# Expert matrices as one stream of 2 MB transfers, first expert round written out

## The diff under test

The two expert matrices are put together on the host into one array `w12` of 32 experts x 6 blocks of 2 MB, in which each block holds for each of the 128 partitions 16 KB in one piece: for w1 two steps (rows of 128 k and of the next 128), for w2 two steps (four rows of 4 KB). Then

- a chunk is 2 MB (`CHUNK = 2 * SLOT`), 6 to an expert, 192 in all in place of 384; `chunks_used` still counts 1 MB steps (`STEPS`, 12), and a chunk is waited for once for its two steps;
- there are 10 places of 2 MB. To make 2 MB neighbours, `xs` is laid ahead of `r1` and the buffers of the masks ahead of `r3`. All but the first place are used to the end; the one over the masks is given up 12 chunks before the end, and `gfin` is loaded then;
- the order of the first uses and the waits ahead of them are new;
- all 32 experts of the first round are written out on SyncE and on TensorE, and the loops there are gone; ScalarE and VectorE loop as before.

```diff
-CHUNKS = 12
-ERING = 16
-PLACES = 21
+STEPS = 12
+CHUNK = 2 * SLOT
+CHUNKS = 6
+ERING = 8
+PLACES = 10
...
-        END = GROUP * CHUNKS
+        END = NE * CHUNKS
         first = [
...
+            (o_masks, END - 2 * CHUNKS),
+            (o_bias + 3 * CHUNK, END),
             (o_bias, END),
             (o_gates, END),
+            (o_bias + CHUNK, END),
+            (o_bias + 2 * CHUNK, END),
             (o_split, END),
+            (o_split + CHUNK, END),
             (o_hT, END),
+            (o_xs, END),
         ]
...
-        gain_free = 1 + max(c for c, p in enumerate(plan) if first[p[0]][0] == o_masks)
+        gain_free = 2 * (1 + max(c for c, p in enumerate(plan) if first[p[0]][0] == o_masks))
...
             def chunk(e, j, slot, loaded):
-                if j < KD:
-                    dst, src = slot, w1_k[e, :, j, :]
-                else:
-                    dst = slot.rearrange("p (k n) -> p k n", k=2)
-                    src = w2_k[e, :, 2 * (j - KD):2 * (j - KD) + 2, :]
-                sp.dma_start(dst, src).then_inc(loaded, 16)
+                sp.dma_start(slot, w12[e, j, :, :]).then_inc(loaded, 16)
             former_use = (
...
+                ((hmax_ready, 2 * NH), (piece_used, P_BA)),
+                ((low_ready, 42),),
+                ((logit_read, NH), (low_ready, 44)),
+                ((merged, 4),),
+                ((low_ready, 48),),
+                ((low_ready, 52),),
+                ((piece_used, N_PIECES),),
+                ((piece_used, N_PIECES),),
+                ((parts_done, 1),),
+                ((gather_done, 1),),
             )
             for c in range(END):
                 if c < PLACES:
-                    sp.wait_ge(*former_use[c])
+                    for signal, n in former_use[c]:
+                        sp.wait_ge(signal, n)
                 else:
-                    sp.wait_ge(chunks_used, plan[c][2] + 1)
+                    sp.wait_ge(chunks_used, 2 * plan[c][2] + 2)
...
-            with sp.Fori(1, NE // GROUP) as g:
-                load_group(0, g)
...
-                    w = loaded_chunk(u4, i * CHUNKS + k, written_out)
+                    if k % 2 == 0:
+                        pair_k = loaded_chunk(u4, own_chunk + k // 2, written_out)
+                    w = pair_k[:, (k % 2) * SLOT:(k % 2 + 1) * SLOT]
...
-                for j in range(KD, CHUNKS):
-                    w = loaded_chunk(u4, i * CHUNKS + j, written_out).rearrange("p (k n) -> p k n", k=2)
+                for j in range(KD, STEPS):
+                    if j % 2 == 0:
+                        rows4 = loaded_chunk(u4, own_chunk + j // 2, written_out).rearrange("p (k n) -> p k n", k=4)
+                    w = rows4[:, 2 * (j % 2):2 * (j % 2) + 2, :]
...
-            for i in range(GROUP):
-                expert(0, 0, i)
-            with pe.Fori(1, NE // GROUP) as g:
-                for i in range(GROUP):
-                    expert(0, g, i)
+            for e in range(NE):
+                expert(0, e // GROUP, e % GROUP)
```

More of the change, by code:

```diff
@@ L77, in hybrid_block @@
 def hybrid_block(nc, x, mix_cols, w_in, pool_w, pool_scale, w_bp, w_ba, rel_bias, w_out,
-                 ffn_norm, ffn_cols, w_router, b_router, w1, b1, w2, b2, final_norm, consts, bucket_hot, out):
+                 ffn_norm, ffn_cols, w_router, b_router, w12, b1, b2, final_norm, consts, bucket_hot, out):
     f32, f32r, i32 = mybir.dt.float32, mybir.dt.float32r, mybir.dt.int32
@@ L102, in new @@
             return at(name, off, n, dt)
-        o_xs = top[0]
-        xs = new("xs", TB * D).rearrange("p (b d) -> p b d", b=TB)
         hs = new("hs", TB * D).rearrange("p (b d) -> p b d", b=TB)
@@ L110, in hybrid_block @@
         fold = cst[:, K_FOLD:K_FOLD + NE + 1]
[L111 to L114, removed]
         gffn = new("gffn", D)
@@ L129, in hybrid_block @@
         m8 = stat[:, 40:48]
+        o_xs = top[0]
+        xs = new("xs", TB * D).rearrange("p (b d) -> p b d", b=TB)
         o1 = top[0]
@@ L160, in hybrid_block @@
         iota_r = r1[:, 7232:7296]
+        o_masks = top[0]
+        gfin = new("gfin", D)
+        keepm = new("keepm", TB * SEQ).rearrange("p (b s) -> p b s", b=TB)
+        poolw = new("poolw", 4 * P).rearrange("p (g d) -> p g d", g=4)
         o3 = top[0]
@@ L197, in hybrid_block @@
         xT = at("xT", o_hT, KD * SEQ).rearrange("p (k t) -> p k t", k=KD)
-        def ring_at(pieces):
-            return o_ring + SLOT * ((pieces // 2 - 1) % FRING)
         bank = [ctx.enter_context(nc.psum_tensor(f"bank{i}", [P, HALF], f32)) for i in range(8)]
@@ L256, in hybrid_block @@
         out_saved = sem("out_saved")
-        END = GROUP * CHUNKS
+        END = NE * CHUNKS
         first = [
+            (o_masks, END - 2 * CHUNKS),
+            (o_bias + 3 * CHUNK, END),
             (o_bias, END),
[L264 to L270, removed]
-            (o_gates, END),
[L272 to L276, removed]
+            (o_gates, END),
+            (o_bias + CHUNK, END),
+            (o_bias + 2 * CHUNK, END),
             (o_split, END),
[L278 to L281, removed]
+            (o_split + CHUNK, END),
             (o_hT, END),
-            (o_xs, END - ERING),
+            (o_xs, END),
         ]
-        assert len(first) == PLACES
-        place = [at(f"place{i}", off, SLOT) for i, (off, _) in enumerate(first)]
+        assert len(first) == PLACES and o_masks + SLOT == o3 and o_xs + SLOT == o1 and FRING == 7
+        place = [at(f"place{i}", off, CHUNK) for i, (off, _) in enumerate(first)]
         plan = [(i, 1, None) for i in range(PLACES)]
@@ L296, in hybrid_block @@
             free.append(c)
-        slots = plan[END - ERING:]
-        assert len({p[0] for p in slots}) == ERING
-        gain_free = 1 + max(c for c, p in enumerate(plan) if first[p[0]][0] == o_masks)
+        last = {}
+        for c, p in enumerate(plan):
+            if first[p[0]][1] == END:
+                last[p[0]] = c
+        slots = [plan[c] for c in sorted(last.values())[:ERING]]
+        assert all(c <= END - ERING + n for n, c in enumerate(sorted(last.values())[:ERING]))
+        gain_free = 2 * (1 + max(c for c, p in enumerate(plan) if first[p[0]][0] == o_masks))
         block = ctx.enter_context(nc.Block())
         w_in_k = w_in.rearrange("(k p) n -> p k n", p=P)
-        w1_k = w1.rearrange("e (k p) n -> e p k n", p=P)
-        w2_k = w2.rearrange("e (k p) n -> e p k n", p=P)
         def piece_cols(t, n):
@@ L343, in chunk @@
             def chunk(e, j, slot, loaded):
-                if j < KD:
-                    dst, src = slot, w1_k[e, :, j, :]
-                else:
-                    dst = slot.rearrange("p (k n) -> p k n", k=2)
-                    src = w2_k[e, :, 2 * (j - KD):2 * (j - KD) + 2, :]
-                sp.dma_start(dst, src).then_inc(loaded, 16)
-            former_use = (
[L353 to L373, removed]
+                sp.dma_start(slot, w12[e, j, :, :]).then_inc(loaded, 16)
+            former_use = (
+                ((hmax_ready, 2 * NH), (piece_used, P_BA)),
[8 more added lines that the diff above has]
+                ((gather_done, 1),),
             )
@@ L384, in load_group @@
                     i = slots[c % ERING][0]
-                    sp.wait_ge(chunks_used, (r * NE + g * GROUP) * CHUNKS + c - ERING + 1)
+                    sp.wait_ge(chunks_used, (r * NE + g * GROUP) * STEPS + 2 * (c - ERING + 1))
                     chunk(g * GROUP + c // CHUNKS, c % CHUNKS, place[i], chunk_loaded[i])
-            with sp.Fori(1, NE // GROUP) as g:
-                load_group(0, g)
             sp.wait_ge(count_ready, 1)
@@ L661, in experts_round @@
                         nc.scalar.activation(actT, GA[:, :], ACT.Copy).then_inc(actT_ready, 1)
-                        a.wait_ge(chunks_used, u * CHUNKS + CHUNKS)
+                        a.wait_ge(chunks_used, u * STEPS + STEPS)
                         own = slice((i % 2) * SLOTS, (i % 2 + 1) * SLOTS)
@@ L967, in experts_round @@
                             make_picks(e + 2)
-                        v.wait_ge(chunks_used, u * CHUNKS + KD)
+                        v.wait_ge(chunks_used, u * STEPS + KD)
                         nc.vector.tensor_scalar(gclip, GA[:, :], LIMIT, None, ALU.min).then_inc(gclip_ready, 1)
@@ L978, in experts_round @@
                         make_sel(e + 1)
-                        v.wait_ge(chunks_used, u * CHUNKS + CHUNKS)
+                        v.wait_ge(chunks_used, u * STEPS + STEPS)
                         own = slice((i % 2) * SLOTS, (i % 2 + 1) * SLOTS)
@@ L1269, in loaded_chunk @@
                 else:
-                    pe.wait_ge(chunk_loaded[i], u4 * (16 * TURNS) + 16 * (loads + c // ERING + 1 - TURNS))
+                    pe.wait_ge(chunk_loaded[i], (u4 - NE // GROUP) * (16 * TURNS) + 16 * (loads + c // ERING + 1))
                 return place[i]
@@ L1278, in expert @@
                 own = slice((i % 2) * SLOTS, (i % 2 + 1) * SLOTS)
```

(13 more changed lines are left out.)

## What the kernel has to compute

```
for e in range(N_EXPERTS):                     # 32
    gu = hf @ w1[e] + b1[e]                    # 1024 x 2048
    g_ = minimum(gu[:, :D_FF], 7);  u_ = clip(gu[:, D_FF:], -7, 7)
    act = g_ * sigmoid(1.702 * g_) * (u_ + 1)
    out = out + combine[:, e:e+1] * (act @ w2[e] + b2[e])   # 1024 x 1024
```

## Baseline

| | |
|---|---|
| median of 3 runs | 1141.2 us |
| the profiled execution | 1140.6 us |
| its span, first to last instruction | 1138.8 us |
| TensorE busy | 1073.6 us, 94% of the span |
| VectorE, ScalarE busy | 23%, 18% |
| granted TensorE clock | 0.999 of full speed |
| read from HBM | 435.5 million bytes, 384 GB/s over the span |

### Its profile

How to read it: one execution, slowest core, us unless ns; L and a number is a source line. 1 busy time by engine, 2 the same in 40 slices (tenths; PEclk the granted TensorE clock), 3 DMA queues, 4 the chain that set the end, 5 groups by cost and what they waited for, 6 DMA issues and landing times.

```text
span 1138.8 us, 13512 instructions
## 1 busy us (share of the span) xinstructions
PE 1073.6 (94%) x5148; PEld 471.7 (41%) x5148; DVE 263.3 (23%) x595; ACT 200.2 (18%) x343; POOL 18.0 (2%) x26
## 2 busy tenths in 40 slices
PE   5999999999999999999999998989898989998996
PEld 5987786333333333333333333333232323233332
DVE  4866574111111111111111111111111111011112
ACT  5556643100100010001000100010000100010002
POOL 1200020000000000000000000000000000000000
PEclk9999999999999999999999999999999999999999
DMA  9954789999999999999999999999999999999995
GB/s 347 335 189 143 263 313 354 364 365 378 416 416 416 415 416 417 418 417 418 418 417 417 417 416 417 416 418 416 418 416 418 415 417 418 417 417 418 417 418 208
DMA packets 85741, 436.94 MB, mean 384 GB/s; under 512 B 7128, under 2 KB 8336, under 8 KB 52688
## 3 DMA queue, kind: packets, MB, share of 16 engines
q1 hardware_dynamic: 84320, 431.55, 94.3%
q0 software_dynamic: 1104, 4.75, 1.1%
q10 hardware_dynamic: 288, 0.25, 0.1%
HBM read 435.47 MB, written 2.11 MB: 384 GB/s over the span
## 4 chain that ended last, share of the span: by engine, by line
PE 53%; SPq 22%; DMA 19%; DVE 3%; issue 2%; ACT 1%; DVEq 0%; ACTq 0%
SPq L350 22%; PE bank L1289 21%; DMA place<-in_w 18%; PE bank L1331 10%; PE bank L1024 4%; PE bank L1025 4%; PE bank L1026 4%; PE bank L1217 3%; PE bank L1340 2%; PE bank L1260 1%; DMA ring<-in_w_in 1%; PE bank L1313 1%; DVE r L977 1%; DVE r L973 1%; DVE r L971 1%
## 5 line engine op out<-in xcount | busy, mean ns | idle before, releaser
L1289 PE MATMUL bank<-place,r 128*64 128x512 f32 x2048 | 456.0, 596 | 22.0 <-DMA place<-in_w 20.9
L1289 PEld LDWEIGHTS bank<-place,r 128*64 128x64 f32 x2048 | 139.9, 137 | 333.9 <-issue 266.2
L1331 PE MATMUL bank<-place,r 128*64 128x512 f32 x1024 | 226.8, 595 | 0.0
L970 DVE TENSOR_SCALAR r<-bank 128x512 f32<-128x512 f32 x32 | 22.1, 692 | 505.6 <-PE bank L1289 505.6
L1331 PEld LDWEIGHTS bank<-place,r 128*64 128x64 f32 x1024 | 70.8, 137 | 153.8 <-issue 153.8
L654 ACT ACTIVATE r<-r 128x512 f32<-128x512 f32 x32 | 20.2, 633 | 547.8 <-DVE r L970 547.8
L982 DVE COPY gffn<-bank 64x512 f32<-64x512 f32 x32 | 22.2, 694 | 277.7 <-PE bank L1331 277.7
L702 DVE TENSOR_TENSOR wl<-ring,wh 128x1024 fp32r<-128x1024 f32 (+1 forms) x52 | 64.2, 1244 | 46.3 <-ACT wh L490 45.7
L1217 PE MATMUL bank<-r 32*64 32x512 f32 x264 | 70.9, 613 | 0.0
L1260 PEld LDWEIGHTS bank<-r,hs 128*128 128x128 f32 x544 | 63.4, 192 | 14.4 <-issue 13.7
L1260 PE MATMUL bank<-r,hs 128*128 128x128 f32 x544 | 68.1, 278 | 0.0
(11 more groups left out here) (176 smaller groups left out, 595.4 us busy)
## 6 DMA issues: line engine op xcount, KB each, us to landing
place<-in_w SPq DMA_DIRECT2D x384, 1024.0 KB, 20.9
ring<-in_w_in SPq DMA_DIRECT2D x16, 1024.0 KB, 13.2
ring<-in_w_out SPq DMA_DIRECT2D x4, 1024.0 KB, 5.0
ring<-in_w_branch_pool SPq DMA_DIRECT2D x2, 1024.0 KB, 5.1
ring<-in_w_branch_attn SPq DMA_DIRECT2D x2, 1024.0 KB, 4.9
ring<-in_w_in SPq DMA_DIRECT2D x2, 768.0 KB, 10.4
xs<-in_x SPq DMA_DIRECT2D x2, 512.0 KB, 5.4
skew_dram<-row_dram POOLq DMA_DIRECT2D x1, 1024.0 KB, 8.0
```

The source lines that it names most:

```text
L1289: ins = mm(bk[part, :], xgT[i // 2 % 2][:, k, own], w[:, c1:c1 + HALF], start=False, stop=k == KD - 1)
L1331: ins = mm(YT[part, :], a_k, w[:, kk, c1:c1 + HALF], start=k == 0, stop=k == KD - 1)
```

## Forecast, written ahead of the run

The transfer stream was taken to set the end. Its terms, -22.7 - 4.7 + 1.8 + 2.0 + 1.2 = -22.4 us on a span of 1138.8, gave 1116.4, with 1.8 outside 1118 us; range 1110 to 1135 us.

## On the chip

Change in run time: -1.6%.

The changed kernel takes 1122.2 us (median of 4 runs, 1121.0 to 1122.5) against 1140.8 us for the kernel before on the same chip. The ratio is 0.984, 95% interval 0.9825 to 0.985: 18.6 us faster. The forecast was 1118 us, 22 us faster. The profiled execution took 1122.16 us, its span is 1120.4.

A forecast was written before the change was run, and what follows sets the result against it.

The forecast's parts named there:

- The bound: Whole kernel: the transfer stream sets the end, at 30.18 us an expert against TensorE's own 28.30.
- The price of 16 KB: Weight stream: 2 MB in 16 KB packets cost 4.91 us, a packet 620 ns; -22.7 us.
- The sentence on 425 GB/s: Weight stream: an estimate from the skill page's rate would be 4.93 us for 2 MB, the end 3.6 us later.
- The start: Front of the stream: first chunk issued later, but no pause after 202.8 us; -4.7 us.
- The end: Behind the last w1 landing: two steps remain in place of one, 26.5 us to the end; +1.8 us.
- The program: Instruction queue: 28 more packets from the written-out code, 1.15 us each, spread over 16 engines; +2.0 us.
- landings that get irregular where instruction packets fall: Weight stream: a sign in the profile after that would show the prediction wrong; no size given.
- The gain of the norm: Weight stream: the 512 KB load of `gfin` moves from early pauses to about expert 28; +1.2 us.
- TensorE was not the bound: Rival, whole kernel: nothing waits for transfers any more, span 1108.6, 1110 us, the floor; chance 0.10.
- The rows were not cut: Rival, w1 stream: rows are cut into 8 KB, 2 MB cost 5.00 us, end near 1135 us; chance 0.13.
- no change: Rival, stream: 8 KB rows and program packets on a quarter of the engines together, near 1141 us; chance 0.05.
- The packets of the program do not fall on one engine: Rival, stream: one engine carries all 28 program packets and holds the stream back 32 us, 1148 us; chance 0.06.

The follow-up runs named there:

- The fewer places: Changed kernel with three of its ten places used for the first 24 chunks only, 14 MB in place of 20 from expert 4 on; 1130.7 us, ratio 0.992.
- The loop runs: Changed kernel with only the first 8 or 16 experts written out, the others in a loop on 8 of 10 places; 1118.7 and 1120.8 us.

## Afterwards

### Why the prediction was right, point by point

**The bound** was right: the stream ends last, TensorE's pair stays at 56.59 us, and it waits for transfers only from 856 us on.

**The price of 16 KB** was right. 2 MB take 1093.83 - 1088.92 = 4.91 us in the timeline of TensorE above, and the packet is 617 ns against 620 worked out from the earlier trace rows. Putting the pieces back costs 23 us, the forecast's term was 22.7. The choice of 4.91 between the bounds of 4.90 and 4.95 was a judgement, and that it came out so close is in part luck: 4.95 would have put the end 7 us later. The sentence on 425 GB/s from the Trainium skill (DMA: Bandwidth & Descriptors, Bandwidth) was near, a little below the 427 GB/s that the stream holds here. Its table is of transfers issued from GpSimd, those here are issued from SyncE, which the comparison with 341 GB/s for 1 MB left out.

**The start** was right to 1 us. Chunk 9 landed at 203.8 us against 202.8 worked out; the stream ran without a pause from there. Its issue and the time from there to its landing:

```profile
192.17 0.33 SPq L334 DMA_DIRECT2D place<-in_w  x1
...
DMA to landing us min/median/max: 11.6/11.6/11.6
```

The fewer places show that the working holds for other numbers of places.

**The end** was right: 26.6 us behind the last w1 landing against 26.5.

**The program** is the term that was mis-sized: 2.0 us were worked out, about 6 were paid, and that is the whole miss of 4 us. The last w1 chunk was to land at 1086.6 + 3.2 = 1089.8 us; it landed at 1093.8. Of these 4.0 us, 1.0 is the start; the unbroken stream took back 1.3 (4.903 a chunk, the mean of the 29 from 203.8 to 345.9 us, in place of 4.91, 180 times); the other 4.3 are slips beyond the 3.2 us that were worked out. Where they fall can be read chunk by chunk. The timeline of SyncE gives four issues in a row, and the view of line 334 the time from each to its landing:

```profile
376.19 0.33 SPq L334 DMA_DIRECT2D place<-in_w  x1
379.63 0.33 SPq L334 DMA_DIRECT2D place<-in_w  x1
387.78 0.33 SPq L334 DMA_DIRECT2D place<-in_w  x1
391.22 0.33 SPq L334 DMA_DIRECT2D place<-in_w  x1
```

```profile
DMA to landing us min/median/max: 19.1/19.1/19.1
...
DMA to landing us min/median/max: 20.5/20.5/20.5
...
DMA to landing us min/median/max: 18.7/18.7/18.7
...
DMA to landing us min/median/max: 20.0/20.0/20.0
```

The landings are 395.3, 400.1, 406.5 and 411.2: steps of 4.8, 6.4 and 4.7 us. The long step is a slip of 1.4 us. Such a step comes four times in the stream, at 406, 629, 851 and 1084 us, each with a small one of 0.3 us some 26 us ahead of it, and the step behind it is 0.16 us short: 1.55 us together. The instruction queue between them (407 to 629 us, 629 to 851 and 851 to 1084 each show this same line):

```profile
q8 instruction: 8, 0.13, 0.2%
```

So eight packets of program cost the stream 1.55 us, nearly all of it at the eighth. The prediction had named landings that get irregular where instruction packets fall as a sign of being wrong; they are here, and they mark this term. The 1.0 us at the start is of the same kind: chunk 7 landed at 194.1 us, 6.3 us behind chunk 6 where 4.9 were worked out, just behind the program packet of 192.0 us, and that is eight packets ahead of the one of 404.3 us.

The forecast shared the packets' time out over 16 engines, and took the 416 GB/s of five packets as evidence for that; five were too few to see a step that comes once in eight. What happens can be read from the semaphore of a chunk, which each transfer raises in 16 steps, as many as there are engines. At 416 us eight of the steps come within 1.0 us, and the other eight 1.6 to 3.5 us behind the first. At 638 us the first eight are as close as before and the others are 3.1 to 5.1 us behind, at 861 us 4.7 to 6.6. So eight steps fall back by about 1.55 us in each round of eight packets, and the other eight do not. If each step is one engine's, which no view names, eight of the engines take the packets in turn, one costs its engine 1.55 us, and the stream, whose chunk has landed only at the last step, goes by the slowest of these eight. The sum in place of the forecast's is then 32 packets between 205 and 1090 us x 1.55 / 8 = 6.2 us: both the price of a packet (1.15 us) and the number of engines (16) were off. The packets that came on top were 24 (42 against 18), not 28. The loop runs agree: with 20 and 12 packets fewer the stream falls behind by 4.4 and 2.7 us less, where 20 and 12 x 1.55 / 8 are 3.9 and 2.3.

**The gain of the norm** cost what was worked out: the one other long step, near 1014 us, is 1.3 us against 1.2.

**The rivals.** TensorE was not the bound: its floor is a span of 1108.6 us, and without the 4.3 us of further slips and the 1.0 us at the start the last landing would have given 1115. The rows were not cut, and no change is out by 18.6 us. The packets of the program do not fall on one engine, but the mechanism of that rival, the slowest engine holding back the chunk, is the one that made the miss.

The Trainium skill (Runtime: NRT & Kernel Launch, Instruction fetch mechanics) calls the fetch mostly hidden and prefers full unrolling. For TensorE the first is so here. For a stream that sets the end it is not: 20 blocks of 16 KB fewer were worth 3 to 4 us.

### What to carry to other kernels

When a stream of weights sets the end, first count its packets: here about 12 ns of each do not depend on its size, so laying out the weights so that one partition's share is contiguous was worth more than any change to the number of transfers or to the waits. A pause of such a stream (9.8 us here), a transfer of something else in it (1.3 us) and the program that is fetched (1.55 us for eight blocks) are paid at the end, even where no engine waits at the time. And a small cost that lands on one of several parallel engines should be sized on the slowest of them, not on the mean.

### What the runs showed that was not expected

Transfers to 64 neighbouring partitions ran at half the rate for most of their run: 219 GB/s and 1211 ns for a packet of 16 KB between 600 and 700 us, against 426 GB/s and 618 ns when the same bytes go to every other partition. The loss was not constant: between 1500 and 1600 us the rate was 324 GB/s. By then the 32 steps in which the two halves of a chunk land lay 16 us and more apart, where they had lain 5.5 us apart at the start, so that different engines were in different halves at one time. The Trainium skill (DMA: Bandwidth & Descriptors, Rules for kernel authors) advises against two transfers to disjoint halves, because they share the same engines and so gain nothing; here they lost half, up to some 1200 us. The Trainium skill (DMA: Bandwidth & Descriptors, The descriptor swizzle) has each engine of a 128-partition transfer write one port, those for partitions 0 to 63 on the even ports; 16 engines that write 64 neighbouring partitions would then share 8 ports, which fits the factor of two and the gain from engines that drift apart, but no view here shows ports, and the side that is read was not tried by itself. In that run the granted clock of TensorE was 0.859 of full speed on average (its two levels are 2.4 GHz, here 1.00, and 1.2), and TensorE waited for chunks throughout (134 times, 473 us between 200 and 1800 us); in the runs of the other kernels it was 0.997 to 1.0.
